# Weight layouts in HBM, the order of the first loads, the order of score and output products, and a new plan for layer 0

**Profiler page.** One profiled execution on the slowest core, in us unless ns is written; L12 is line 12 of the kernel. 1 busy time (PEld: TensorE's weight loads), 2 busy tenths in 40 slices (PEclk: granted clock), 3 DMA queues, 4 the chain that ended last, 5 costly groups with the idle time before them and its releaser, 6 DMA issues.

```text
span 811.0 us, 14577 instructions; the slowest of 8 cores (805.2 to 811.1 us)
## 1 busy us (share of the span) xinstructions
PE 691.0 (85%) x4536; PEld 396.6 (49%) x4536; DVE 480.4 (59%) x801; ACT 508.5 (63%) x881; POOL 267.3 (33%) x307
## 2 busy tenths in 40 slices
PE   1038997499988879999999988999999999987894
PEld 0036653356554655464444445566466466443342
DVE  2315477677788767632556885275565566564397
ACT  3647998776888775354433554376676676665385
POOL 8000134454345532231152201214334424312174
PEclk9999996888999886769757998999999999996898
DMA  9999481913844304213349877754277447217134
GB/s 164 275 162 121 61 86 34 99 25 49 106 77 61 64 13 74 41 28 52 62 92 241 250 179 98 92 82 40 55 103 75 78 71 79 58 41 231 41 131 181
DMA packets 109722, 78.51 MB, mean 97 GB/s; under 512 B 50216, under 2 KB 102084, under 8 KB 109648
## 3 DMA queue, kind: packets, MB, share of 16 engines
q0 software_dynamic: 74048, 33.87, 38.2%
q1 hardware_dynamic: 35600, 43.72, 17.0%
HBM read 89.42 MB, written 22.02 MB: 137 GB/s over the span
## 4 chain that ended last, share of the span: by engine, by line
PE 65%; DVE 11%; DMA 8%; ACT 7%; issue 7%; POOL 1%; DVEq 0%; ACTq 0%; POOLq 0%; SPq 0%
PE P L786 15%; DMA mem<-ada_w 6%; PE P L959 5%; PE S L786 4%; PE O L786 4%; PE Y L786 2%; PE P L924 2%; PE S L802 2%; PE X L786 2%; PE O L1050 1%; PE O L802 1%; PE Y L1016 1%; DVE mem L1666 1%; DVE mem L1661 1%; DMA y<-mem 1%
## 5 line engine op out<-in xcount | busy, mean ns | idle before, releaser
L786 PE MATMUL P<-hT,mem 128*128 128x512 bf16 x728 | 173.4, 387 | 9.7 <-ACT mem L1299 7.2
L786 PEld LDWEIGHTS P<-hT,mem 128*128 128x128 bf16 x728 | 71.0, 100 | 92.8 <-issue 20.7
L1949 POOL TENSOR_TENSOR mem<-mem 128x512 bf16<-128x512 f32 x24 | 27.7, 1155 | 146.4 <-ACT mem L1338 146.4
L1146 ACT ACTIVATE mem<-mem 128x1024 bf16<-128x1024 f32 x30 | 31.7, 1056 | 36.1 <-DVE mem L1651 25.9
L1917 POOL TENSOR_TENSOR ogT<-ogT,mem 128x512 bf16<-128x512 bf16 x24 | 30.8, 1285 | 64.6 <-ACT mem L1261 63.8
L1558 DVE TENSOR_TENSOR_SCAN mem<-consts_sb,mem 128x516 f32<-128x516 f32 x36 | 48.6, 1350 | 3.7
L1859 POOL TENSOR_TENSOR xe<-mem,zero 128x8 f32<-128x8 f32 x36 | 15.0, 420 | 101.5 <-DVE mem L1558 101.3
L1692 DVE TENSOR_TENSOR mem<-P,mem 128x512 bf16<-128x512 f32 x32 | 21.9, 683 | 41.5 <-PE P L786 41.5
L959 PE MATMUL P<-mem,hT 128*128 128x256 bf16 x384 | 45.3, 273 | 0.2 <-DVE mem L1695 0.2
L1714 DVE TENSOR_TENSOR mem<-S,mem 128x512 bf16<-128x512 f32 x48 | 32.7, 684 | 18.4 <-PE S L1028 18.4
L786 PE MATMUL S<-hT,mem 128*128 128x512 bf16 x152 | 40.7, 420 | 0.0
(11 more groups left out here) (378 smaller groups left out, 1722.6 us busy)
## 6 DMA issues: line engine op xcount, KB each, us to landing
mem<-ada_w POOLq DMA_DIRECT2D x12, 1024.0 KB, 15.4
mem<-x SPq DMA_DIRECT2D x24, 512.0 KB, 11.8
y<-mem SPq DMA_DIRECT2D x15, 512.0 KB, 3.8
mem<-w_in_odd POOLq DMA_DIRECT2D x24, 256.0 KB, 8.1
mem<-w_in_even POOLq DMA_DIRECT2D x21, 256.0 KB, 10.8
st_r<-mem SPq DMA_DIRECT2D x16, 256.0 KB, 4.3
mem<-w_in_even POOLq DMA_DIRECT2D x6, 512.0 KB, 12.0
hT<-y SPq DMA_DIRECT2D x6, 512.0 KB, 8.6
```

What stands on the lines that cost most here:

```text
L786: mm = eng.matmul(bank[:, :], lhsT=W[:, kc, c0:c0 + 128], rhs=hT[:, kc, tok0:tok0 + 512], start=kc == 0, stop=kc == 7)
L1146: eng.activation(out=junk, in_=src, func=AF.Square, accum_out=stat[:, b:b + 1]).then_inc(*line_.up(key + ("sq",)))
L1949: eng.tensor_tensor(out=rs1, in0=r1, in1=sg1[:, p * 512:(p + 1) * 512], op=ALU.mult).then_inc(*g_w.up((h, p)))
```

**Old kernel.**

| what | value |
|---|---|
| median of 3 runs | 814.41 us (813.53 to 827.71) |
| profiled execution | 813.43 us, span 811.0 us |
| spans of the 8 cores | 805.2 to 811.1 us |
| TensorE busy | 691.0 us, 85% of the span |
| ScalarE, VectorE, POOL busy | 508.5, 480.4, 267.3 us |
| software DMA queue | 74048 packets, 33.87 MB, 38.2% of 16 engines |
| hardware DMA queue | 35600 packets, 43.72 MB, 17.0% |
| chain that ended last | TensorE 65%, VectorE 11%, DMA 8%, ScalarE 7%, issue 7% |

**Computes.**

```
shift, scale, gate = SiLU(cond) @ ada_w[l] + ada_b[l]
h = RMSNorm(x) * (1 + scale) + shift
x = x + gate * Mixer(h)
```

```
scores = mask * (k_dec^T q_dec)          # within a chunk
o      = scores @ v + S_prev^T q_dec     # within the chunk, and from the state
S      = g * S + k_dec^T v
```

**Modification.** Four things, in one diff.

1. **Layout and issue of weights.** The host now lays each weight tile out as SBUF wants it, `[128 partitions, all columns of the partition]`, so each load is one transfer with one contiguous row per partition (4096 float32 for most) where it was eight pieces per partition of 128 to 512 columns. `load_h0` was 3 or 4 transfers and `load_l1` 3; each is now one.
2. **First loads.** All of them are in POOL's queue, in this order: `x` of quad 2, `x` of quad 0, four of `ada_w`, `W` of head 0, `V` of group 0, `x` of quad 1, `W` and `V` of the next, `Wl`; `setup` comes after. Roots are taken for a quad at once. The transposes and modulations of layer 0 (`h`), and the norms of quad 1 (`s`, `e`, `c`), are steps of the plan, in all eight banks. New waits protect memory that is now shared (value buffer 1, gate buffer 1, `Ep`, `sq`, `rr` wait for the transposes of a quad).
3. **Order of products.** A score step issues its four wide products, then its four narrow ones. An output step takes V, state, state, V, V, state, state, V over its four blocks.
4. **The plan.** Costs of several steps and all of `EARLIER` are new, so the order of all of layer 0 is another one.

```diff
         for i, q in enumerate(QORD):
-        add("-", ("H", q), 9.0 * i)
+        late = q == QORD[2]
+        ...
+        for kc in range(8):
+            side = "ACT" if kc % 2 == 0 else "DVE"
+            add("PE", ("h", q, kc), 0.5, *[at("DVE", ("c", 4 * q + j)) for j in range(4) if late])
+            add(side, ("h", q, kc), 0.8, at("PE", ("h", q, kc)))
+            take("bank", 8, ("PE", ("h", q, kc)), (side, ("h", q, kc)))
...
-                add("PE", ("S",) + e + (s,), 1.12, at("DVE", ("M",) + e), old)
+                add("PE", ("S",) + e + (s,), 0.45, at("DVE", ("M",) + e), old)
...
-                add("PE", ("O",) + e, 0.72, (("DVE", ("g", p, q, s)), -1.5), old,
+                add("PE", ("O",) + e, 0.62, (("DVE", ("g", p, q, s)), -1.5), old, *[at("PE", ("h", q_, kc)) for q_ in (0, 1) for kc in range(8)],
...
 EARLIER = { ... every value new ... }
...
                 for j in range(4):
-                    c = j * 128
-                    near, far = (c, c + 64) if d == 0 else (c + 64, c)
-                    eng.matmul(bank[:, far:far + 64], lhsT=K[:, c:c + 128], rhs=Q[:, far:far + 64], start=True, stop=True)
+                    far = j * 128 + (64 if d == 0 else 0)
+                    eng.matmul(bank[:, far:far + 64], lhsT=K[:, j * 128:(j + 1) * 128], rhs=Q[:, far:far + 64], start=True, stop=True)
+                for j in range(4):
+                    near = j * 128 + (0 if d == 0 else 64)
                     mm = eng.matmul(bank[own, near:near + 64], lhsT=K[:, near:near + 64], rhs=Q[:, near:near + 64], start=True, stop=True)
...
-                    for d in range(2):
-                        eng.matmul(out, lhsT=v0[g % 2][:, b, vc:vc + 128], rhs=PT[d][q][s][:, j * 128:(j + 1) * 128], start=d == 0, stop=False)
-                    for t, (a, r) in enumerate(terms):
-                        mm = eng.matmul(out, lhsT=a, rhs=r, start=False, stop=t == len(terms) - 1)
+                    own = [(v0[g % 2][:, b, vc:vc + 128], PT[d][q][s][:, j * 128:(j + 1) * 128]) for d in range(2)]
+                    turn = own + terms if j % 2 == 0 else terms + own
+                    for t, (st, r) in enumerate(turn):
+                        mm = eng.matmul(out, lhsT=st, rhs=r, start=t == 0, stop=t == len(turn) - 1)
...
+            def square_x(b):
+                act.wait_ge(*ld_x[b // 4].end())
+                if b not in first_blocks:
+                    act.wait_ge(*p_m0.end())
+                eng.activation(out=xn0[b], in_=x0[b], func=AF.Square, accum_out=stat[:, b:b + 1]).then_inc(*a_sx.up(b))
...
+            load_x(QORD[0])
+            load_x(QORD[1])
             for cg in range(4):
                 load_m0(cg)
-            setup()
             load_h0(0)
             load_v0(0)
+            load_x(QORD[2])
             load_h0(1)
             load_v0(1)
-            eng.dma_start(out=Wl, in_=w_view(w_in_e_d[0])[:, :, 4000:4128]).then_inc(*ld_l.up("l"))
+            eng.dma_start(out=flat(Wl), in_=w_low_d).then_inc(*ld_l.up("l"))
+            setup()
```

More of the change, by code:

```diff
@@ L123, in plan0, with features @@
     for i, q in enumerate(QORD):
-        add("-", ("H", q), 9.0 * i)
+        late = q == QORD[2]
+        if late:
+            add("-", ("x", q), 9.0)
+            for j in range(4):
+                add("ACT", ("s", 4 * q + j), 1.05, at("-", ("x", q)))
+            add("ACT", ("e", q), 0.5, *[at("ACT", ("s", 4 * q + j)) for j in range(4)])
+            for j in range(4):
+                add("DVE", ("c", 4 * q + j), 0.75, at("ACT", ("e", q)))
+        for kc in range(8):
[3 more added lines that the diff above has]
+            take("bank", 8, ("PE", ("h", q, kc)), (side, ("h", q, kc)))
+    for what, us in ((("W", 1), 16.0), (("V", 0), 3.0), (("V", 1), 19.0), (("U",), 21.0)):
+        add("-", what, us)
+    def features(q):
+        return [at("ACT" if kc % 2 == 0 else "DVE", ("h", q, kc)) for kc in range(8)]
     for n in range(6):
@@ L127, in plan0 @@
         if n >= 2:
-            add("POOL", ("W", n), 3.7, *[at("PE", u) for u in units0(n - 2) if u[0] not in "lyz"])
+            add("POOL", ("W", n), 1.0, *[at("PE", u) for u in units0(n - 2) if u[0] not in "lyz"])
         for u in own:
             k, q = u[0], u[2]
-            deps = [at("-", ("H", q))]
-            if n >= 2 and k not in "lyz":
-                deps.append(at("POOL", ("W", n), 12.0))
+            deps = features(q) if k not in "yz" else []
+            if n and k not in "lyz":
+                deps.append(at("POOL", ("W", n), 12.0) if n >= 2 else at("-", ("W", 1)))
+            if k == "l":
+                deps.append(at("-", ("U",)))
             if k in "yz":
@@ L149, in plan0 @@
                     m = n - 2 if n < 4 else 2 + half if n == 4 else 4
-                    before = [at("DVE", ("O", m, q, half if n == 5 else 0))] if n >= 2 else []
+                    before = [at("DVE", ("O", m, q, half if n == 5 else 0))] if n >= 2 else [at("PE", ("h", 0, kc)) for kc in range(8)] if n else []
                 add("DVE", u, 0.7, at("ACT", u), *before)
@@ L164, in plan0 @@
                 before = [at("PE", ("O", m, q, 0)) for m in (2, 3) for q in range(3)]
-            add("PE", u, 1.78, at("-", ("H", i // 2)), at("POOL", ("V", g), 10.0) if g >= 2 else None, *early(before))
+            if g == 1:
+                before = [at("PE", ("h", 1, kc)) for kc in range(8)]
+            add("PE", u, 1.78, at("POOL", ("V", g), 10.0) if g >= 2 else at("-", ("V", g)), *(features(i // 2) + early(before)))
             add("ACT", u, 0.6, at("PE", u), *before)
@@ L169, in plan0 @@
     for i, (la, cg) in enumerate(ADA):
[L170 to L173, removed]
+        own = [at("PE", ("m",) + ADA[i - 1])] if i else [at("DVE", ("c", 4 * QORD[2] + j)) for j in range(4)]
+        add("POOL", ("Z", la, cg), 1.0, at("DVE", ("M", min(i, 4), 2, 0)), at("PE", ("z", 5, 1)) if la == 0 else None, *own)
+        alls = [x for q in QORD for x in features(q)] if not i else []
+        add("PE", ("m", la, cg), 1.0 if la else 1.9, at("POOL", ("Z", la, cg), 14.0), None if la else (("-", ("G",)), -1.5), *early(alls))
+        add("DVE", ("m", la, cg), 0.3 if la else 0.7, at("PE", ("m", la, cg)), None if la else at("-", ("G",)), *alls)
         take("bank", 8, ("PE", ("m", la, cg)), ("DVE", ("m", la, cg)))
@@ L237, in plan0 @@
     for h in range(2):
-        add("POOL", ("w", h), 2.8, done5)
+        add("POOL", ("w", h), 1.0, done5)
     for c in range(2):
@@ L603, in build_program @@
         ld_c1 = line("ld_consts1", ["c"], 16)
-        ld_x = [line("ld_x%d" % b, ["x"], 16) for b in range(NB)]
+        ld_x = [line("ld_x%d" % q, ["x"], 16) for q in range(3)]
         ld_m0 = [line("ld_ada0_%d" % i, ["a"], 16) for i in range(4)]
@@ L619, in build_program @@
         ld_cs = line("ld_cossin", ["c", "s"], 16)
-        ld_wh = [line("ld_Wh%d" % i, [(h, w) for h in range(i, 8, 2) for w in "kqg"], 16) for i in range(2)]
+        ld_wh = [line("ld_Wh%d" % i, list(range(i, 8, 2)), 16) for i in range(2)]
         ld_wv = [line("ld_Wv%d" % i, list(range(i, 4, 2)), 16) for i in range(2)]
@@ L1826, in load_h0 @@
                     pool.wait_ge(*p_u0.at(last0([u for u in units0(n - 2) if u[0] not in "lyz"])))
-                for j, (place, c0, ncol) in enumerate(cols0(n)):
-                    eng.dma_start(out=Wh[n % 2][:, :, place:place + ncol], in_=w_view(w_in_e_d[0])[:, :, c0:c0 + ncol]).then_inc(*ld_h0[n % 2].up((n, j)))
+                eng.dma_start(out=flat(Wh[n % 2]), in_=w_h0_d[n]).then_inc(*ld_h0[n % 2].up(n))
             def load_v0(g):
```

182 lines of the change are left out of this document (100 added, 82 removed), and 8 rows, old and new, of the table EARLIER.

**Effect.** The kernel now needs 5.8% less time.

The time fell from 814.0 us (813.53 and 814.41; two more runs took 827.71 and 895.93) to **766.42 us** (4 runs, 765.59 to 766.67); the ratio is 0.942, with a 95% interval of 0.940 to 0.944. The profiled execution took 766.67 us, 2.4 more than its span of 764.3, as before.

The account below looks back on a forecast made before the run. TensorE was taken as the bound: its wait for `ada_w` before the first projection at 69.03 us, then its work, idle time and lower clock in layer 0. 813.4 - 9 - 17 - 9 = 778.4, plus 1: 779 us, range 757 to 803.

Parts of the forecast that it names:

- First loads: Head, loads ahead of the first projection: last column product at 47.2 us, first projection at 54.8, 14.2 us earlier.
- The weights decide: Head: the weights of head 0, following by 54.8 us, set the first projection, not the modulations (5.6 us together).
- What that gives back: Transposes, 3.5 us on TensorE, and 11.7 us on ScalarE move into the busy part; head term taken as -9.
- Score steps: Layer 0, eight score products regrouped by shape: 0.62 us saved a step, 48 steps, 29.8 us.
- Output steps: GLA heads of layer 0: eight changes a step become four at 0.07 us, 12 steps, 3.4 us, up to 5.3.
- How much reaches the end: Of the step savings, 17 of 18.3 us in the GLA heads and 9 of 14.9 elsewhere: 26, between 12 and 35.
- New order at 0, clock at 0.84: Layer 0: the new order of steps taken as worth 0, and the sum has the mean clock at 0.84.
- Between the layers: Store and load of `x` between the layers, 11.6 + 4.3 us: +12 or -6 possible from longer rows, 0 taken.
- ScalarE paces the first four heads: Rival, first four heads: head gives 2.5 us, early score steps nothing; 794 us, up to 802; chance 0.17.
- The score steps do not get shorter: Rival, layer 0: narrow products slow by themselves, regrouping saves only the outputs' 3 us; 802 us; chance 0.07.
- The clock comes back too: Rival, layer 0: denser steps and fewer waits give a mean clock of 0.90, 341 us; total 754; chance 0.13.
- The slower rival: Layer 0 from 55 us: new order breaks TensorE's run; at clock 0.74 total 828 us, at 0.72 838; chance 0.08.

**Why the prediction was right, and where it was not.**

The forecast was 779 in a range of 757 to 803; 766.4 is in it, 13 us faster than forecast. By its steps:

**First loads.** The forecast was 47.2 us for the last column product and 54.8 for the first projection. TensorE's timeline on the slowest core:

```profile
41.03 1.00 PE L767 MATMUL O<-scondT,mem 128*128 128x6 bf16 x32 [5.46 <-DMA mem<-ada_w]
47.75 1.00 PE L767 MATMUL O<-scondT,mem 128*128 128x6 bf16 x32 [5.72 <-DMA mem<-ada_w]
...
53.99 1.67 PE L813 MATMUL O<-hT,mem 128*128 128x512 bf16 x7 [0.16 <-issue]
...
68.92 0.58 PE L785 MATMUL S<-identb,mem 128*128 128x128 bf16 x4 [3.91 <-ACT mem L1244]
71.59 0.58 PE L785 MATMUL S<-identb,mem 128*128 128x128 bf16 x4 [2.08 <-DVE mem L1610]
```

15.0 us for 14.2. "I give the long rows nothing" held nearly for `ada_w`, the last column product at 47.75 us for 47.2, and missed for head 0's weights: by the layout undone the long rows carry some 2 us of the last `ada_w`, 6 to 10 of the first projection and 16 of the whole. "The weights decide" missed too: on this core they are there in time, and the modulation and the transposes decide, 6.2 us behind the last column product. The two misses left the number standing: that the term came out within 1 us is luck.

**What that gives back.** The cover for quad 1 "just holds" was wrong: 3.9 and 2.1 us of idle stand there. It fails by another way than TensorE waiting for quad 1. ScalarE's timeline on the same core:

```profile
63.55 1.06 ACT L1182 ACTIVATE mem<-mem 128x1024 bf16<-128x1024 f32 x1 [4.95 <-DMA mem<-x]
...
68.20 0.58 ACT L1244 ACTIVATE mem<-S 128x512 f32<-128x512 f32 x1
```

In its fixed order ScalarE stands 4.95 us for `x` of quad 1, does the four square sums, and only then empties the PSUM bank S, for which TensorE's last transposes of quad 0 wait. The 5.2 us of give-back as a whole no run isolates.

**Score steps.** The term was mis-sized: 0.67 us a step, near the bound of 0.70, for the 0.62 taken. A narrow product between equals costs 28 ns, neither the 58 that I had put it near nor the 53 that stands beside it. The 58 was misread: the eight products of the earlier trace rows at 126.77 us belong to an HGRN2 head, and TensorE's timeline, which starts them at 126.60, has stationary operands of 128 columns and 128 moving ones, so that the 55 ns of their moving side explain them.

```profile
126.60 0.61 PE L865 MATMUL O<-mem 128*128 128x128 bf16 x8
```

48 x 0.67 = 32 us.

**Output steps.** Mis-sized as well: 0.40 us a step for 0.28. The four products of the earlier trace rows were three: in quad 2 a block has one state product, not "one record of a pair is missing". Then 0.36 is 3 x 0.055 and two changes of 0.10. In 12 steps 4.8 us in place of 3.4, within the 5.3 given as the upper end.

**How much reaches the end.** I let 9 of 14.9 us through in the first heads, and 26 in all. Undoing the score order costs about 34 us of stage: TensorE's busy time rises from 331 us to 373 or so, its idle time falls from 56 to 48. So the waits absorb 8 of 42 us in the new plan; in the old plan 20 of 45, and some 25 came through.

**New order at 0, clock at 0.84.** The step that failed. Neither effect is 0: idle time took 20 us and the clock gave 20, and only as they cancel did the sum hold; that is luck. Nor do they need the new plan: the score order alone, in the old plan, has both, idle time from 37 to 58 us and the clock from 0.85 to 0.90. But the clock is not the score order's alone either. With the score order undone the kernel after keeps 0.89 to 0.90, queue and plan alone have 0.87 to 0.89, and with the short steps but the old priorities it is 0.86. It rises with each of several orders, and not as idle time shrinks; what sets it, no run here separates.

**Between the layers.** 0 was right. TensorE runs output projections to 478 us while the chain stands on `y` and `x`; from its last one to layer 1 are 15.9 us before and 14.3 after. By TensorE's timelines the stage from the first projection to the last output projection is 409 us before and 379 after (54.0 to 433.1). The sign of 355 to 370 did not come; it was reckoned from 461 us as the end, and did not follow from the sum.

**The rivals.** "ScalarE paces the first four heads" did not decide, yet its mechanism is there: the five longest waits, 22 us, name ScalarE, which is busy 86 of 100 us from 150 to 250 us. "The score steps do not get shorter" fell, 1.12 to 0.45. "The clock comes back too" came true in its clock, 0.90, and not in its 754, since it left out the idle time. The slower rival needed 0.74; even the old priorities gave 0.86.

Put together, the forecast had -14.2 us up to the first projection and -20.8 in layer 0 (26 of steps, less the 5.2 given back); measured are -15.0 and -31.5. The steps' term was 11 us too small, and two opposite effects of 20 us each were left out.

**What to carry to other kernels.**

Count changes of stationary shape, on leaving a group too, and group by shape: the price here is 0.11 us each, as much as four products of 64 columns. Before rows are made longer in one DMA queue, look at what the other queue carries to the same deadline, and put loads with one deadline in one queue in order of need. When steps change, fit the planner's table to the new graph before judging it; here the old table in the new graph cost 37 us, the shorter score steps alone gave 13, queue and plan alone nothing, and all together 48. And a stage's time is work by clock plus idle time: forecast each of the three, as here two of them moved by 20 us with nothing to see in the sum.

**What the hardware showed that I had not expected.**

A change of rows (128 to 64) and one of columns (128 to 64) of the stationary operand cost the same, 0.10 to 0.12 us. An order of a few short products moved TensorE's clock over a whole layer: 0.85 to 0.90 by the scores in the old plan, 0.85 to 0.86 or 0.89 by the outputs. And cores that run one program differ in it: in the kernel before with the new score order six cores show 0.88 to 0.91 in layer 0 and two 0.82 and 0.83, 10 to 16 us longer than the mean of the six, with the same instructions. The two have long stretches at the third pace, 2.1 us for eight projections, the others next to none. Why those two, the runs do not say; with the old output order in the new kernel it was again two cores of a die, at 0.80.
